# Dense weight pieces and small parameters laid out on the host in load order, small parameter loads issued behind x

### What does this kernel compute?

```python
def reference(x, c, ...):
    c_act = jax.nn.silu(c)
    for l in range(2):
        mod = c_act @ ada_w[l] + ada_b[l]                    # ada_w[l]: 1024 x 6144
        sh1, sc1, g1, sh2, sc2, g2 = split(mod, 6)
        h = rms_norm(x, norm_mix[l]) * (1 + sc1) + sh1
        if l == 0:  # q, k, v, index heads, conv inputs from one projection, 1024 x 2760
            y = hybrid_mixer(h, hy_w_in[0], hy_q_norm[0], hy_k_norm[0], hy_conv_w[0], hy_w_out[0], cos, sin)
        else:       # q, k, v, gates, output gate from one projection, 1024 x 3088
            y = mlstm_mixer(h, ml_w_in[0], ml_b_gates[0], ml_out_norm[0], ml_w_out[0])
        x = x + g1 * y
        h = rms_norm(x, norm_ffn[l]) * (1 + sc2) + sh2
        # router: h @ w_group + b_group, h @ w_expert + b_expert; top group, top 2 of its 8 experts
        x = x + g2 * hier_moe(h, moe_w_group[l], moe_b_group[l], moe_w_expert[l], moe_b_expert[l],
                              moe_w_gate[l], moe_w_up[l], moe_w_down[l])
    return x
```

### Which lines change?

The host now hands over adaLN, input projection and output projection weights as pieces in which each partition's 16 KB stand together, in the manner of the expert pieces. The two narrow pieces (200 and 16 columns) become arrays of their own. Norm weights, the query and key gains, gate biases and router biases are stored already repeated for 128 partitions, so that no load is a broadcast. The query and key gains become one load instead of two, router weights one instead of two, router biases one instead of two; the counts that are waited for follow. GpSimd waits for x before it issues the gains, the convolution weights and the gate biases; the first norm weight is still issued at once. What is computed on the core is unchanged.

```diff
--- before.py
+++ after.py
@@ -66,14 +66,19 @@
     return t
 
 
+HY_COLS = ((0, 512), (512, 512), (1024, 200), (1224, 512), (1736, 512), (2248, 512))
+ML_COLS = ((2048, 16), (0, 512), (512, 512), (1024, 512), (1536, 512), (2064, 512), (2576, 512))
+WIDE = [(l, a) for l, cols in enumerate((HY_COLS, ML_COLS)) for a, n in cols if n == 512]
+
+
 def weight_stream():
 
 
     ada = [[("ada", l, n, 0) for n in range(12)] for l in range(DEPTH)]
 
-    hy = [("in", 0, a, n) for a, n in ((0, 512), (512, 512), (1024, 200), (1224, 512), (1736, 512), (2248, 512))]
-
-    ml = [("in", 1, a, n) for a, n in ((2048, 16), (0, 512), (512, 512), (1024, 512), (1536, 512), (2064, 512), (2576, 512))]
+    hy = [("in", 0, a, n) for a, n in HY_COLS]
+
+    ml = [("in", 1, a, n) for a, n in ML_COLS]
     out = [[("out", l, n, 0) for n in range(2)] for l in range(DEPTH)]
     s = ada[0][:4] + hy[:4] + ada[0][4:6] + hy[4:] + ada[0][6:] + out[0] + ada[1][:6]
     s += [("experts", 0, 0, 0)]
@@ -82,11 +87,11 @@
     return s
 
 
-def decoder_kernel(nc, x, c, ada_w, ada_b, norm_mix, norm_ffn, hy_w_in, hy_q_norm, hy_k_norm, hy_conv_w,
-                   hy_w_out, ml_w_in, ml_b_gates, ml_out_norm, ml_w_out, moe_w_group, moe_b_group,
-                   moe_w_expert, moe_b_expert, moe_gu, moe_w_down, consts, out):
+def decoder_kernel(nc, x, c, ada_b, ada_w, in_w, in_hy_tail, in_ml_gates, out_w, norms, qk_gain, conv_w,
+                   gate_bias, router_w, router_b, moe_gu, moe_w_down, consts, out):
 
     stream = weight_stream()
+    in_row = {(l, a): i for i, (l, a) in enumerate(WIDE)}
     at, n = {}, 0
     for piece in stream:
         at[piece] = n
@@ -388,13 +393,13 @@
                 kind, l, a, w = piece
                 n = at[piece]
                 if kind == "ada":
-                    load(n, None, 0, ada_w[l].rearrange("(p k) n -> p k n", k=KC)[:, :, 512 * a:512 * a + 512], 512)
+                    load(n, None, 0, ada_w[l, a], SLOT, 1)
+                elif kind == "in" and w == 512:
+                    load(n, None, 0, in_w[in_row[(l, a)]], SLOT, 1)
                 elif kind == "in":
-                    src = hy_w_in[0] if l == 0 else ml_w_in[0]
-                    load(n, None, 0, src.rearrange("(p k) n -> p k n", k=KC)[:, :, a:a + w], w)
+                    load(n, None, 0, in_ml_gates if l else in_hy_tail, KC * w, 1)
                 elif kind == "out":
-                    src = hy_w_out[0] if l == 0 else ml_w_out[0]
-                    load(n, None, 0, src.rearrange("(k p) n -> p k n", k=KC)[:, :, 512 * a:512 * a + 512], 512)
+                    load(n, None, 0, out_w[l, a], SLOT, 1)
                 else:
                     def load_expert(turn, u, e):
                         for j in range(2):
@@ -415,29 +420,26 @@
 
         @block.gpsimd
         def _(pool):
-            pool.dma_start(gam[:, :], norm_mix[0:1, :].to_broadcast([P, D])).then_inc(gam_in, 16)
-            pool.dma_start(gam9[:, 0:8, :], hy_q_norm.unsqueeze(1).to_broadcast([P, 8, HD])).then_inc(param_in, 16)
-            pool.dma_start(gam9[:, 8, :], hy_k_norm.to_broadcast([P, HD])).then_inc(param_in, 16)
-            pool.dma_start(cwr[:, :], hy_conv_w[0].rearrange("j (c p) -> (j c) p", p=P)).then_inc(param_in, 16)
-            pool.dma_start(bgate, ml_b_gates.to_broadcast([P, 2 * HEADS])).then_inc(param_in, 16)
+            pool.dma_start(gam[:, :], norms[0]).then_inc(gam_in, 16)
+            pool.wait_ge(x_in, 16 * NT)
+            pool.dma_start(RD[:, 1408:1984], qk_gain).then_inc(param_in, 16)
+            pool.dma_start(cwr[:, :], conv_w).then_inc(param_in, 16)
+            pool.dma_start(bgate, gate_bias).then_inc(param_in, 16)
             gi = 0
             for l in range(DEPTH):
                 for w in range(2):
                     if gi:
                         pool.wait_ge(gam_free, gi)
-                        src = (norm_mix if w == 0 else norm_ffn)[l:l + 1, :]
-                        pool.dma_start(gam[:, :], src.to_broadcast([P, D])).then_inc(gam_in, 16)
+                        pool.dma_start(gam[:, :], norms[2 * l + w]).then_inc(gam_in, 16)
                     gi += 1
                     if l == 1 and w == 0:
                         pool.wait_ge(gam_free, gi)
-                        pool.dma_start(gam[:, :], ml_out_norm.to_broadcast([P, D])).then_inc(gam_in, 16)
+                        pool.dma_start(gam[:, :], norms[2 * DEPTH]).then_inc(gam_in, 16)
                         gi += 1
                 if l:
                     pool.wait_ge(rparam_free, l)
-                pool.dma_start(rw[:, :, 0:NG], moe_w_group[l].rearrange("(p k) n -> p k n", k=KC)).then_inc(rparam_in, 16)
-                pool.dma_start(rw[:, :, NG:], moe_w_expert[l].rearrange("(p k) n -> p k n", k=KC)).then_inc(rparam_in, 16)
-                pool.dma_start(rb[:, 0:NG], moe_b_group[l:l + 1, :].to_broadcast([P, NG])).then_inc(rparam_in, 16)
-                pool.dma_start(rb[:, NG:], moe_b_expert[l:l + 1, :].to_broadcast([P, NE])).then_inc(rparam_in, 16)
+                pool.dma_start(rw[:, :, :].rearrange("p k n -> p (k n)"), router_w[l]).then_inc(rparam_in, 16)
+                pool.dma_start(rb[:, :], router_b[l]).then_inc(rparam_in, 16)
 
 
         @block.tensor
@@ -526,7 +528,7 @@
             def router_logits(l, t):
                 pe.wait_ge(ht_act, NT * (2 * l + 1) + t + 1)
                 pe.wait_ge(ht_dve, NT * (2 * l + 1) + t + 1)
-                pe.wait_ge(rparam_in, 64 * (l + 1))
+                pe.wait_ge(rparam_in, 32 * (l + 1))
                 for k in range(KC):
                     last = mm(bank[5][:, 36 * t:36 * t + 36], hT[:, k, t * P:(t + 1) * P], rw[:, k, :],
                               start=(k == 0), stop=(k == KC - 1))
@@ -598,7 +600,7 @@
                 pe.wait_ge(ht_dve, 2)
                 for i, (a, n) in enumerate([(0, 512), (512, 512), (1024, 200)]):
                     project_tokens(("in", 0, a, n), ((2 + 2 * i, 0), (3 + 2 * i, 0)), n)
-                pe.wait_ge(param_in, 16 * 4)
+                pe.wait_ge(param_in, 16 * 3)
 
                 nc.tensor.transpose(bank[1][:, 16:28], cwr, ident[0:12, 0:12]).then_inc(cwt_done, 1)
 
@@ -1240,7 +1242,7 @@
                 v.tensor_reduce(qss.rearrange("p (t g) -> p t g", t=NT), qsq, AX, ALU.add).then_inc(qss_ready, 1)
                 dve.wait_ge(qstd_ready, 1)
                 step(v.reciprocal(qrs, qrs))
-                dve.wait_ge(param_in, 4 * 16)
+                dve.wait_ge(param_in, 3 * 16)
                 for t in range(NT):
                     qk = patt[:, t, 0:576].rearrange("p (g d) -> p g d", d=HD)
                     step(v.tensor_tensor(qk, qk, bc(qrs[:, 9 * t:9 * t + 9], HD), ALU.mult))
@@ -1430,7 +1432,7 @@
                 if l == 1:
                     rows(6)
                 dve.wait_ge(rlog_done, l + 1)
-                dve.wait_ge(rparam_in, 64 * (l + 1))
+                dve.wait_ge(rparam_in, 32 * (l + 1))
                 step(v.tensor_tensor(LG, bank[5][:, 0:72].rearrange("p (t n) -> p t n", t=NT), mid(rb, NT), ALU.add))
                 v.memset(small[:, 0:1], 0.0).then_inc(rparam_free, 1)
 
@@ -1574,9 +1576,39 @@
 
 
 
-_INS = ['x', 'c', 'ada_w', 'ada_b', 'norm_mix', 'norm_ffn', 'hy_w_in', 'hy_q_norm', 'hy_k_norm', 'hy_conv_w', 'hy_w_out',
-        'ml_w_in', 'ml_b_gates', 'ml_out_norm', 'ml_w_out', 'moe_w_group', 'moe_b_group', 'moe_w_expert', 'moe_b_expert',
-        'moe_gu', 'moe_w_down']
+_INS = ['x', 'c', 'ada_b', 'ada_w', 'in_w', 'in_hy_tail', 'in_ml_gates', 'out_w', 'norms',
+        'qk_gain', 'conv_w', 'gate_bias', 'router_w', 'router_b', 'moe_gu', 'moe_w_down', 'consts']
+
+
+def packed_inputs(given):
+
+    import numpy as np
+
+    g = {name: np.asarray(a) for name, a in given.items()}
+    rows = [g["hy_w_in"][0].reshape(P, KC, -1), g["ml_w_in"][0].reshape(P, KC, -1)]
+    heads = [np.broadcast_to(g["hy_q_norm"], (8, HD)), g["hy_k_norm"]]
+    gains = [g["norm_mix"], g["norm_ffn"]]
+    every = np.concatenate([np.stack(gains, 1).reshape(2 * DEPTH, D), g["ml_out_norm"]])
+    router = np.concatenate([g["moe_w_group"], g["moe_w_expert"]], -1)
+    bias = np.concatenate([g["moe_b_group"], g["moe_b_expert"]], -1)
+    both = [g[m].reshape(DEPTH, NE, P, 2, KC // 2, DE) for m in ("moe_w_gate", "moe_w_up")]
+    outs = np.stack([g["hy_w_out"][0], g["ml_w_out"][0]])
+    return {
+        "x": g["x"], "c": g["c"], "ada_b": g["ada_b"],
+        "ada_w": g["ada_w"].reshape(DEPTH, P, KC, 12, 512).transpose(0, 3, 1, 2, 4).reshape(DEPTH, 12, P, SLOT),
+        "in_w": np.stack([rows[l][:, :, a:a + 512].reshape(P, SLOT) for l, a in WIDE]),
+        "in_hy_tail": rows[0][:, :, 1024:1224].reshape(P, -1),
+        "in_ml_gates": rows[1][:, :, 2048:2064].reshape(P, -1),
+        "out_w": outs.reshape(DEPTH, KC, P, 2, 512).transpose(0, 3, 2, 1, 4).reshape(DEPTH, 2, P, SLOT),
+        "norms": np.broadcast_to(every[:, None, :], (2 * DEPTH + 1, P, D)),
```

(16 more changed lines are left out.)

### What did one profiled run look like?

One profiled execution on the slowest core, in us unless ns is written; L12 is line 12 of the kernel. 1 busy time (PEld: TensorE's weight loads), 2 busy tenths in 40 slices (PEclk: granted clock), 3 DMA queues, 4 the chain that ended last, 5 costly groups with the idle time before them and its releaser, 6 DMA issues.

```text
span 1378.1 us, 26197 instructions
## 1 busy us (share of the span) xinstructions
PE 1054.0 (76%) x10613; PEld 629.6 (46%) x10614; DVE 396.4 (29%) x1146; ACT 191.1 (14%) x391; POOL 11.3 (1%) x21
## 2 busy tenths in 40 slices
PE   1699989778888566667679999899976667656665
PEld 0257634345555333335448544566643334324332
DVE  0318724423122222122250242713222211122213
ACT  0102211111111011101021321221110111001100
POOL 0000000000000000000000000000000000000000
PEclk9799988889889999889889999789998988898887
DMA  9996667899999999999999526447799999999995
GB/s 233 378 373 232 228 260 315 350 388 431 429 427 429 429 427 429 428 429 429 425 378 387 207 72 253 184 176 310 320 429 427 429 429 427 428 430 427 429 429 240
DMA packets 72417, 492.00 MB, mean 357 GB/s; under 512 B 5296, under 2 KB 6412, under 8 KB 47796
## 3 DMA queue, kind: packets, MB, share of 16 engines
q1 hardware_dynamic: 70576, 486.39, 86.3%
q0 software_dynamic: 1184, 3.26, 1.4%
q10 hardware_dynamic: 612, 1.70, 0.3%
HBM read 490.29 MB, written 1.05 MB: 357 GB/s over the span
## 4 chain that ended last, share of the span: by engine, by line
DMA 47%; PE 38%; DVE 8%; issue 3%; SPq 2%; ACT 2%; DVEq 0%; ACTq 0%
DMA ring<-in_moe_gu 31%; DMA ring<-in_moe_w_down 15%; PE bank L818 9%; PE bankacc L575 4%; PE bank L558 4%; PE bank L839 4%; PE bankacc L587 3%; PE bank L575 3%; SPq L385 2%; PE bank L793 2%; PE bank L803 2%; DMA ring<-in_ada_w 1%; PE bank L587 1%; DVE hbuf L1197 1%; PE bank L531 1%
## 5 line engine op out<-in xcount | busy, mean ns | idle before, releaser
L818 PE MATMUL bank<-ring,hTb 128*32 128x256 f32 x4096 | 302.6, 448 | 199.4 <-DMA ring<-in_moe_gu 155.5
L818 PEld LDWEIGHTS bank<-ring,hTb 128*32 128x32 f32 x4096 | 144.7, 125 | 326.7 <-DMA ring<-in_moe_gu 181.1
L839 PE MATMUL bank<-ring,RA 128*32 128x256 f32 x2272 | 143.8, 394 | 32.4 <-DMA ring<-in_moe_w_down 28.1
L1514 DVE TENSOR_TENSOR RA<-RA,bank 128x128 f32<-128x128 f32 x71 | 27.1, 382 | 487.6 <-ACT RA L1097 487.6
L839 PEld LDWEIGHTS bank<-ring,RA 128*32 128x32 f32 x2272 | 73.5, 112 | 89.8 <-DMA ring<-in_moe_w_down 39.4
L1526 DVE SCALAR_TENSOR_TENSOR RA<-RB,small 128x256 f32<-128x256 f32 x71 | 34.4, 485 | 213.9 <-PE bank L839 213.9
L810 PE MATMUL bankacc<-RB,RA 32*128 32x256 f32 x1168 | 90.4, 426 | 2.0 <-DVE RA L1529 2.0
L793 PE MATMUL bank<-hTb,hbuf 128*128 128x96 f32 x704 | 86.8, 283 | 4.4 <-DVE hTb L1472 4.4
L793 PEld LDWEIGHTS bank<-hTb,hbuf 128*128 128x128 f32 x704 | 83.2, 198 | 12.1 <-issue 6.7
L1097 ACT ACTIVATE RA<-bank 128x128 f32<-128x128 f32 x71 | 19.7, 278 | 463.9 <-PE bank L818 463.9
L477 PE MATMUL bankacc<-ring,cz 128*32 128x512 f32 x384 | 48.5, 648 | 38.8 <-DMA ring<-in_ada_w 33.0
(11 more groups left out here) (296 smaller groups left out, 863.5 us busy)
## 6 DMA issues: line engine op xcount, KB each, us to landing
ring<-in_moe_gu SPq DMA_DIRECT2D x128, 2048.0 KB, 39.8
ring<-in_moe_w_down SPq DMA_DIRECT2D x64, 2048.0 KB, 38.9
ring<-in_ada_w SPq DMA_DIRECT2D x24, 2048.0 KB, 19.6
ring<-in_ml_w_in SPq DMA_DIRECT2D x6, 2048.0 KB, 18.8
ring<-in_hy_w_in SPq DMA_DIRECT2D x5, 2048.0 KB, 19.9
ring<-in_hy_w_out SPq DMA_DIRECT2D x2, 2048.0 KB, 7.9
ring<-in_ml_w_out SPq DMA_DIRECT2D x2, 2048.0 KB, 19.6
gam<-in_norm_mix POOLq DMA_DIRECT2D x2, 512.0 KB, 9.7
```

The source lines that it names most:

```text
L818: last = mm(bank[5][32 * j:32 * j + 32, 0:2 * P], tokens[:, KC // 2 * i + k, :], w[i][:, :, k, P * j:P * j + P], start=(i + k == 0), stop= ...
L839: last = mm(bank[6][32 * j:32 * j + 32, 0:256], HID[:, f, :], w[2][:, f, 256 * j:256 * j + 256], start=(f == 0), stop=(f == FC - 1))
```

### What were the times without the change?

| | |
|---|---|
| median of 3 runs | 1381.8 us (1377.13 to 1398.96) |
| profiled execution | 1379.89 us, span 1378.1 us, mean granted clock 0.891 |
| TensorE matmul busy | 1054.0 us (76%) |
| VectorE / ScalarE busy | 396.4 us (29%) / 191.1 us (14%) |
| chain by engine | DMA 47%, PE 38%, DVE 8%, issue 3%, SPq 2%, ACT 2% |
| DMA | 492.00 MB, mean 357 GB/s over the span |
| rate, expert loops where transfers limit | 427 to 431 GB/s (for example 420 to 680 us) |
| rate, dense pieces of layer 1 | 387 GB/s at 720 to 740 us, 106 GB/s at 780 to 820 us |
| waits of TensorE matmuls for a dense piece before 260 us | 33.0 us, all for the first four adaLN pieces |
| chain at the entry to the expert loop of layer 0 | "issue" pieces of 2.38, 4.43 and 5.67 us between 266 and 290 us |

### What did the forecast say?

The prediction took transfers to bound the start, until the fourth adaLN piece lands. It summed 10 us, 2 us and 2 to 3 us to about 15 us: 1381.8 - 15 = 1367 us, range 1358 to 1378 us.

### Did it help?

Faster: a run takes 0.91% less time than it did.

The changed kernel takes 1371.13 us (median of 20 runs, 1363.5 to 1391.49), the kernel before 1385.04 us on the same chips (20 runs, 1372.79 to 1410.83). The ratio is 0.9909, 95% interval 0.9885 to 0.9932, which is 12.6 us less (1385.04 x 0.0091), between 9.4 and 15.9 us. The profiled execution took 1369.08 us, span 1367.2 us, against 1378.1 us before: 10.9 us less. These kernels run in a faster and a slower state; a ratio compares executions in the faster one alone, so it can differ from the quotient of the medians, and the profiled executions are of the faster one too, except that of the changed kernel without its wait for x (slower) and the single one of the query gain as 2 KB rows (not known).

A forecast was written before the change was run, and what follows sets the result against it.

The forecast's parts named there:

- The hole would close, for 10 us: From 8 to 24 us transfers move 36 to 212 GB/s against 388, a 10.8 us shortfall; removing it was to give 10 us.
- The dense layout, 2 us: First four adaLN pieces, 8.4 MB: contiguous at 428 GB/s instead of 388, 19.6 against 21.6 us, 2 us less.
- the blocked issue, 2 to 3 us: At the start, the blocked issue of 21.84 us eases as pieces need fewer descriptors, perhaps 2 to 3 us more.
- Faster dense transfers buy nothing later: After the start, dense stages of both layers wait for TensorE and VectorE, not pieces, so faster dense transfers gain nothing there.
- The saving of the start reaches the end: About 15 us saved before the first expert blocks survives, as releases starting the transfer-bound expert stream move forward too.
- The way to a slower kernel: Hole has another cause, only 2 us won, expert-loop entry gaps of 12.5 us double: about 1392 us; over 2% slower, 0.02.

### Why was the prediction right, and what it did not see?

The prediction was about 15 us less, 1367 us; measured were 12.6 us less (9.4 to 15.9) and 1371.13 us.

**The main cause.** The kernel before loaded the query gain as a broadcast: the same 256 B of device memory, 1024 times, while the first weights, x and the constants were on their way. For about 16 us all transfers together moved 36 to 212 GB/s instead of 388 GB/s, and TensorE got the fourth adaLN piece, on which everything hangs, at 44.06 us. With all small parameters laid out as separate rows, and nothing else changed, it came at 32.60 us and the kernel took 0.9907 of its time; with the query gain alone read from 1024 separate addresses, in runs of the same 256 B, it came at 34.05 us. The change gains 12.6 us (0.9909, interval 0.9885 to 0.9932), and the end of the repeated reading is its largest part: at the fourth piece, 15.01 us earlier in the changed kernel, the separate addresses give 10.01 us, longer runs for the same load 0.48 us, the other small loads and their place behind x 0.97 us, and the dense layout 3.55 us. Each figure is from one trace per kernel. In the totals the query gain from separate addresses took 0.995 (interval 0.9924 to 0.9976), 6.9 us less, where all small parameters together took 12.9 us off; these intervals overlap, so the totals alone don't size its part.

How the one load holds up the others shows in the share of the DMA engines' time that the queue of GpSimd's loads takes from 8 to 24 us: 72.0% with the one address, 10.1% with separate ones, for about the same 0.5 MB. Why reads of one place take so long, no run here shows.

**The hole would close, for 10 us: right.** The prediction put the fall of the rate to the broadcast loads of small parameters and priced it at 10 us. With the small parameters alone laid out, the fourth piece came 11.46 us earlier, and the query gain as 2 KB rows gave 10.49 us of that. The prediction gave the layout and the moment of the small loads as one remedy. Taken apart, only the layout counts: the old broadcasts held back until x was in moved the hole from 8 to 24 us to some 16 to 36 us and made the fourth piece 3.54 us later (ratio 1.0034, interval 0.9994 to 1.0073), and the changed kernel without the wait took up the fourth piece at 30.18 us instead of 29.05 us with a ratio of 0.9906.

It is not the shortness of the runs either: from 1024 separate addresses they cost 0.48 us against rows of 2 KB (34.05 against 33.57 us). The Trainium skill, page "DMA: Bandwidth & Descriptors", section "Why small descriptors are slow (HBM only)", gives a descriptor of 256 B an overhead of 27%, which for 0.26 MB at 388 GB/s is 0.2 us by estimate. The trace's 0.48 us is small as well, so run length is no explanation of a hole of 10 us.

**The dense layout, 2 us, and the blocked issue, 2 to 3 us: the sum a little high, the second reason not borne out.** The second term of the prediction was a higher rate for longer runs (2 us) and the easing of an issue of SyncE that stood blocked for 21.84 us (2 to 3 us). With the small parameters already repaired, the dense layout moved the fourth piece from 32.60 to 29.05 us: 3.55 us for the 4 to 5 us forecast. With the broadcasts still there it moved it from 44.06 to 40.50 us, 3.56 us. The rate accounts for most of it: the kernel with dense runs of 2 KB moves 380 to 396 GB/s in that stretch, the changed one 401 to 442 GB/s. Most of the blocked issue was a symptom of the hole: in the kernel with the small parameters alone an issue is still blocked for 9.82 us while the transfers behind it run at full rate, so easing it had little to give. What shorter issues may give shows in the first 4 us, 139 GB/s in the changed kernel against 90: 0.2 MB, or 0.5 us at 388 GB/s by estimate. And of the 3.55 us only 2.67 us are left at the output projection of layer 0 (192.38 against 189.71 us): one step lies at half clock in the changed kernel, six spreading matmuls that take 2.13 us at a granted clock of 0.76 in that window, against 1.18 us at 1.00. In the totals the dense layout does not show beside the repaired small parameters: 0.9909 with it, 0.9907 without. Alone it took 0.9936 (interval 0.9885 to 0.9987), too wide to size it. That the fourth piece comes 15.01 us earlier, where the prediction added up to about 15 us, is in part luck: the closed hole gave more than its 10 us and the dense layout less than its 4 to 5 us.

**Faster dense transfers buy nothing later: right.** From the first projection to the second half of the output projection of layer 0 it is 140.37 us before and 140.38 us after, and from the first projection of layer 1 to its router 156.55 us before and 156.60 us after, though a 2 MB adaLN piece now lands 15.1 us after its issue instead of 19.6 us. Slots come free at the pace of TensorE there.

**The saving of the start reaches the end: right as a mechanism, and hidden in one trace by something else.** In the kernel with the small parameters alone the lead is 11.46 us at the fourth piece, 10.99 us at the start of layer 1 and 11.02 us at the end. In the profiled execution of the changed kernel it falls from 14.06 us to 7.29 us within the expert loop of layer 0, because TensorE stands for 11.81 us with no wait on any engine or transfer, and again for 4.22 and 5.25 us, and the instruction queue reads nine packets more (43 instead of 34), all nine in the 60 us of these gaps. Of the 6.8 us 3.5 us come back at the start of layer 1's expert loop, where TensorE had a lower clock in the trace of before (0.83 against 1.00). That is how a start 15.01 us shorter ends 10.9 us shorter in that pair of traces. Whether the change makes such gaps likelier is open. In one trace each, the three kernels with the dense layout showed one, two and two long gaps, and the five with the old dense pieces none, none, none, one and three. The times of both kernels spread over about as much, 38 us before and 28 us after.

**The way to a slower kernel did not come.** It asked for a hole of another cause and for twice the time in which TensorE stands without a visible wait (issue gaps) at the entry to the expert loop. The entry gaps were 12.5 us before and 10.5 us after (1.88, 4.23 and 4.36 us).

### What carries over to other kernels?

When transfers run far below their rate while the DMA engines look busy, look for a load that reads one short piece of device memory many times, and store it repeated on the host (to load it once and spread it on the core was not tried here); to move it to another time only moves the hole. Small loads with rows of their own could stay ahead of x here, for about a microsecond. Judge a saving at the start by its lead at a few fixed steps along the chain before judging it by two totals: the lead tells what was saved, and where it is lost tells to what.

### What did the runs show of the hardware that was not expected?

- Repeated reads of one place hold up all transfers, not only their own. 1024 reads of the same 256 B took about 16 us (the load landed 15.8 us after its issue when it ran behind x), some 15 ns for each (an estimate, 15.8 us / 1024), and all queues together moved as little as 30 GB/s meanwhile, with the DMA engines shown at a busy share of 0.69 to 1.44. In the kernel before, the queue of these loads took 72.0% of the DMA engines' time from 8 to 24 us for 0.47 MB. A broadcast of one 4 KB row to 128 partitions did no such harm: the kernel that only stored the query gain as 2 KB rows still had it at the start and moved 390, 364 and 320 GB/s from 4 to 16 us.
- Longer runs in one queue delay the small loads of the others. With dense pieces in rows of 16 KB, x lands 25.0 us after its issue and c 8.9 us; with runs of 2 KB and the small parameters repaired, 9.6 and 1.8 us. The Trainium skill, page "DMA: Bandwidth & Descriptors", section "Queues, rings and completion order", says that each DMA engine takes turns between queues a packet at a time. By that, x with its 4 KB rows gets a smaller share beside longer rows; the trace agrees (25.0 against 9.6 us). Here it costs nothing, but with nothing to spare: GpSimd's wait for x ends at 30.99 us, when TensorE has just finished the fourth piece (29.05 + 1.97 us). A kernel that needs x first would pay.
- In the middle of an expert loop TensorE sometimes stands with no wait on any engine or transfer: a gap of 8 to 12 us, then two of 4 to 5 us, and nine packets more on the instruction queue, none to three times in an execution. The one in the changed kernel's trace took the lead over the kernel before from 13.7 to 2.2 us, of which 6.7 us came back. The one in the trace with the query gain as 2 KB rows came at 612 us, near the end of the loop: a lead of 10.40 us at the output projection of layer 0 was -6.01 us at the first projection of layer 1.
